# Key page gathers issued in pairs behind matmul pieces, and a new order of the first transfers

### What does this kernel compute?

```python
proj = x @ w_in                      # x: 1024 tokens x 1024, and 8 decode tokens
z, xbc, dt, q, k, v, gates = jnp.split(proj, IN_SPLITS, axis=-1)
xbc, conv_state = causal_dwconv(xbc, conv_prev, conv_w, conv_b)   # xs, B, C
dt = jax.nn.softplus(dt + dt_bias)
y, h_last = ssd_scan(xs_h, dt, a, bm, cm, h0)
...
k_past = gather_pages(cache_k, page_table)   # 8 sequences x 16 pages x 128 keys
v_past = gather_pages(cache_v, page_table)
attn_out = attend(q, k, v, sb_logit_bias) @ w_attn_br
x = layer_norm(ALPHA * x + mixed @ w_out, ...)
hid = jnp.square(jax.nn.relu(x @ w_up))
x = layer_norm(ALPHA * x + hid @ w_down, ...)
```

### What was edited?

The first transfers come in another order: x's first tile in two parts, wdt after the second tile of x, each second weight half one tile later. The second tile of x is split (xh, xl) in halves like the first. The dt steps of the first two tiles run behind the second k step of U_B. U_B+2 and U_B+3 now raise s_piece in the middle of each piece, and the key pages are gathered in eight pairs: the first behind U_B+1 as before, six behind a piece each, the last right behind the seventh; the value pages count on from there.

```diff
+        def x_landed(k):
+            return s_x[k], 32 if k == KT - 1 else 16
+        def x_parts(k):
+            return ((0, XHALF), (XHALF, NT)) if k < 2 else ((0, NT),)
+        def x_split(k, n):
+            return 2 * k + n + 1 if k < 2 else k + 3
...
-            sp.dma_start(wdt, wdt_in).then_inc(s_w[0], 16)
             load_half(0, 0)
             for k in range(KT):
-                if 1 <= k <= 2:
-                    load_half(k - 1, 1)
-                sp.dma_start(xin[k], x_in[:, k, :]).then_inc(s_x[k], 16)
                 if k == 0:
+                    sp.dma_start(xin[0][:, 0:XHALF], x_in[:, 0, 0:XHALF]).then_inc(s_x[KT - 1], 16)
+                    sp.dma_start(xin[0][:, XHALF:NT], x_in[:, 0, XHALF:NT]).then_inc(s_x[0], 16)
                     load_half(1, 0)
+                else:
+                    if k == KT - 1:
+                        sp.wait_ge(s_x[k], 16)
+                    sp.dma_start(xin[k], x_in[:, k, :]).then_inc(s_x[k], 16)
+                if k == 1:
+                    sp.dma_start(wdt, wdt_in).then_inc(s_w[0], 16)
+                if 2 <= k <= 3:
+                    load_half(k - 2, 1)
...
-            pe.wait_ge(s_w[0], 16)
...
             for k in range(KT):
-                pe.wait_ge(s_x[k], 16)
-                op = dt_step(k)
-                if k == KT - 1:
-                    op.then_inc(s_unit, 1)
+                if k >= 2:
+                    pe.wait_ge(*x_landed(k))
+                    op = dt_step(k)
+                    if k == KT - 1:
+                        op.then_inc(s_unit, 1)
                 pe.wait_ge(s_wl, 1 + 2 * (k >= FIRST))
                 for n in range(3):
-                    pe.wait_ge(s_xl, k + 2 if k or n else 1)
+                    pe.wait_ge(s_xl, x_split(k, min(n, 1)))
                     op = k_step(U_B, 3, k, n)
+                if k == 1:
+                    pe.wait_ge(s_w[0], 16)
+                    dt_step(0)
+                    dt_step(1)
...
-            all_tokens(U_B + 2, 3, [lambda i: turn_b(0) if i == 2 * KT + 2 else None])
+            all_tokens(U_B + 2, 3, [lambda i: turn_b(0) if i == 2 * KT + 2 else None], pages=True)
...
-            all_tokens(U_B + 3, 0, [lambda i: turn_b(1) if i == 2 * KT else None])
+            all_tokens(U_B + 3, 0, [lambda i: turn_b(1) if i == 2 * KT else None], pages=True)
...
             pool.wait_ge(s_unit, U_B + 2)
-            for n in range(3):
-                key_pages(n)
+            key_pages(0)
             keep_tail(1, 17)
-            for n in range(3, 7):
-                key_pages(n)
+            for n in range(4):
+                pool.wait_ge(s_piece, n + 1)
+                key_pages(1 + n)
             keep_tail(2, 18)
+            for n in range(4, 6):
+                pool.wait_ge(s_piece, n + 1)
+                key_pages(1 + n)
             key_pages(7)
...
-                pool.wait_ge(s_piece, n + 1)
+                pool.wait_ge(s_piece, 6 + n + 1)
                 load_pages(cache_v, s_vpg, 2 * n, 2 * n + 2)
```

More of the change, by code:

```diff
@@ L810, in split_x @@
             def split_x(k):
-                act.wait_ge(s_x[k], 16)
-                for lo, hi in ((0, XHALF), (XHALF, NT)) if k == 0 else ((0, NT),):
+                for n, (lo, hi) in enumerate(x_parts(k)):
+                    act.wait_ge(*(x_landed(k) if k or n else (s_x[KT - 1], 16)))
                     nc.scalar.copy(xh[:, k, lo:hi], xin[k][:, lo:hi]).then_inc(s_xh, 1)
@@ L845, in _ @@
             for k in range(KT):
-                if 1 <= k <= 2:
-                    split_half(k - 1, 1)
                 split_x(k)
@@ L850, in _ @@
                     split_half(1, 0)
+                if 2 <= k <= 3:
+                    split_half(k - 2, 1)
             act.preload_act_table_set("natural_log_exp_and_others")
@@ L1138, in split_x @@
             def split_x(k):
-                for n, (lo, hi) in enumerate(((0, XHALF), (XHALF, NT)) if k == 0 else ((0, NT),)):
-                    dve.wait_ge(s_xh, k + 2 if k or n else 1)
+                for n, (lo, hi) in enumerate(x_parts(k)):
+                    dve.wait_ge(s_xh, x_split(k, n))
                     tt(xl[:, k, lo:hi], xin[k][:, lo:hi], xh[:, k, lo:hi].bitcast(F32), ALU.subtract).then_inc(s_xl, 1)
@@ L1562, in key_pages @@
                 load_pages(cache_k, s_kpg, 2 * n, 2 * n + 2)
-            pool.wait_ge(s_xl, KT + 1)
+            pool.wait_ge(s_xl, KT + 2)
             pool.wait_ge(s_unit, U_DT + 1)
```

### Where does the old version spend its time?

How to read it: one execution, slowest core, us unless ns; L and a number is a source line. 1 busy time by engine, 2 the same in 40 slices (tenths; PEclk the granted TensorE clock), 3 DMA queues, 4 the chain that set the end, 5 groups by cost and what they waited for, 6 DMA issues and landing times.

```text
span 683.7 us, 12726 instructions; the slowest of 8 cores (672.1 to 683.7 us)
## 1 busy us (share of the span) xinstructions
PE 662.8 (97%) x5240; PEld 632.4 (92%) x5240; DVE 358.7 (52%) x553; ACT 305.4 (45%) x527; POOL 236.1 (35%) x328
## 2 busy tenths in 40 slices
PE   7996999999999999999999999999999999999994
PEld 5885998999989999999999999999999999999994
DVE  3464863125988887888878887875112042000013
ACT  4371423217686666678766667676110033110001
POOL 0053302423154665565455655553101122220011
PEclk9997999999999999999999999999999999999998
DMA  8662461328122212222222112227999998999820
GB/s 235 211 187 76 111 215 38 117 64 179 62 78 82 64 38 78 82 82 82 72 77 82 36 63 82 82 82 223 329 337 338 294 283 275 297 284 307 268 84 32
DMA packets 36553, 102.65 MB, mean 150 GB/s; under 512 B 4976, under 2 KB 12688, under 8 KB 36496
## 3 DMA queue, kind: packets, MB, share of 16 engines
q1 hardware_dynamic: 27472, 92.37, 42.6%
q10 hardware_dynamic: 6912, 4.20, 3.1%
q0 software_dynamic: 2112, 5.27, 2.7%
HBM read 98.83 MB, written 2.99 MB: 149 GB/s over the span
## 4 chain that ended last, share of the span: by engine, by line
PE 92%; DVE 2%; ACT 2%; DMA 1%; issue 1%; SPq 0%; DVEq 0%
PE PS L730 29%; PE PS L398 14%; PE PS L400 13%; PE PS L399 13%; PE PS L437 7%; PE PS L443 5%; PE PS L650 4%; PE PS L636 2%; PE PS L619 2%; DMA work<-x 1%; PE PS L599 1%; ACT work L800 1%; PE PS L519 1%; PE PS L601 1%; PE PS L424 1%
## 5 line engine op out<-in xcount | busy, mean ns | idle before, releaser
L398 PE MATMUL PS<-xh,wh 128*128 128x342 f32 x576 | 192.0, 333 | 2.2 <-DVE xl L1141 1.8
L400 PE MATMUL PS<-xh,wl 128*128 128x342 f32 x576 | 185.0, 321 | 4.2 <-issue 4.2
L399 PE MATMUL PS<-xl,wh 128*128 128x342 f32 x576 | 184.8, 321 | 0.4 <-issue 0.3
L800 ACT ACTIVATE work<-work 128x1024 f32<-128x1024 f32 (+5 forms) x82 | 77.4, 946 | 128.9 <-DVE work L1361 71.0
L398 PEld LDWEIGHTS PS<-xh,wh 128*128 128x128 f32 x576 | 109.1, 189 | 17.5 <-issue 17.4
L400 PEld LDWEIGHTS PS<-xh,wl 128*128 128x128 f32 x576 | 109.2, 190 | 4.6 <-issue 4.6
L399 PEld LDWEIGHTS PS<-xl,wh 128*128 128x128 f32 x576 | 109.4, 190 | 0.0
L1167 DVE SCALAR_TENSOR_TENSOR xs<-raw,convp_sb,xs 128x1028 f32<-128x1028 f32 x60 | 82.8, 1379 | 2.1
L1520 DVE SCALAR_TENSOR_TENSOR work<-work,PS 128x129 f32<-128x129 f32 x8 | 2.3, 290 | 101.0 <-PE PS L730 101.0
L437 PE MATMUL PS<-xo,ring 128*128 128x129 f32 (+1 forms) x448 | 53.6, 275 | 0.0
L437 PEld LDWEIGHTS PS<-xo,ring 128*128 128x128 f32 x448 | 51.9, 191 | 0.4 <-issue 0.4
(11 more groups left out here) (233 smaller groups left out, 1143.8 us busy)
## 6 DMA issues: line engine op xcount, KB each, us to landing
ring<-w SPq DMA_DIRECT2D x90, 512.0 KB, 5.5
late<-w SPq DMA_DIRECT2D x72, 512.0 KB, 6.1
work<-x SPq DMA_DIRECT2D x4, 513.0 KB, 10.3
big<-x SPq DMA_DIRECT2D x4, 513.0 KB, 13.1
big<-cum_scr ACTq DMA_DIRECT2D x16, 128.0 KB, 3.4
ring<-w SPq DMA_DIRECT2D x4, 256.0 KB, 5.6
kT_v<-h ACTq DMA_DIRECT2D x16, 64.0 KB, 3.2
hl<-hlast POOLq DMA_DIRECT2D x16, 64.0 KB, 5.0
```

The costliest lines, as they stand in the source:

```text
L398: mm(out, w_hi, hi, start=start, stop=False)
L399: mm(out, w_hi, lo, start=False, stop=False)
L400: return mm(out, w_lo, hi, start=False, stop=stop)
L800: return nc.scalar.activation(out, in_, f, **kw)
```

### How long did it take before?

| | before |
|---|---|
| time, median of 3 runs | 686.28 us (684.6 to 686.95) |
| the profiled execution: time, span | 685.46 us, 683.7 us (core 5) |
| spans of cores 0 to 3 | 674.1, 673.9, 672.1, 673.6 us |
| spans of cores 4 to 7 | 682.1, 683.7, 677.7, 679.4 us |
| mean granted TensorE clock, cores 0 to 3 | 0.996, 0.996, 0.997, 0.993 |
| mean granted TensorE clock, cores 4 to 7 | 0.988, 0.988, 0.994, 0.994 |
| PE busy, PEld busy | 662.8 us (97%), 632.4 us (92%) |
| DVE, ACT, POOL busy | 358.7, 305.4, 236.1 us |
| chain of waits: PE, DVE, ACT, DMA | 92%, 2%, 2%, 1% |

### What was expected?

The prediction took TensorE, busy for 97% of the span, to bound the kernel. It summed 683.7 - 9.6 (stall) - 1.5 (start) = 672.6 us span, plus 1.8 = 674.4 us, and predicted 674.5 us, range 670.5 to 682.

### Faster or slower?

Run time went down by 1.1%.

| | before | after |
|---|---|---|
| time, median of 6 runs each | 686.2 us (684.6 to 689.63) | 679.62 us (677.69 to 680.14) |
| the profiled execution: time, span | 685.46 us, 683.7 us (core 5) | 679.83 us, 677.7 us (core 3) |
| spans of cores 0 to 3 | 674.1, 673.9, 672.1, 673.6 | 674.5, 670.6, 673.6, 677.7 us |
| spans of cores 4 to 7 | 682.1, 683.7, 677.7, 679.4 | 676.2, 675.0, 673.0, 677.4 us |
| PE busy | 662.8 us (97%) | 660.9 us (98%) |

The ratio is 0.9894 (95% interval 0.987 to 0.9919): 1.1% faster, clear of the noise though under 2%, and just over half of what was forecast. Ratios of the experiments are to the kernel before, run beside them.

What follows compares the result with a forecast made beforehand.

Steps and rivals of the forecast that it cites:

- the stall of 9.6 us: Core 5, 50 to 60 us: TensorE busy 4.49 of 10 us; the change should remove most of the 9.6 us.
- pairs with a pause between them: Key gathers at 50 to 60 us: issued like the value gathers, they should remove most of the 9.6 us.
- Late instruction delivery behind the gathers: TensorE on core 5, 50 to 60 us: instructions arriving late behind GpSimd's key gathers explain idling without a semaphore wait.
- The start's 1.5 us: Kernel start: reordered transfers and halved splits bring both first k steps forward, giving back 1.5 us.
- a longer pause before the first k step that lowers the clock: Kernel start: part of the strongest opposite case, about 689 us in all; slower was given 0.07.
- The sum: Whole span: 683.7 - 9.6 - 1.5 = 672.6 us, plus 1.8 us between span and time: 674.4 us.

### Why was the prediction right in direction and too large?

**The main cause.** The change is faster because it breaks up fourteen key page gathers that GpSimd issued in a row. With them in a row, TensorE on three or four cores of one die starts a pass of products only every 0.6 to 1 us instead of every 0.16 us (on the worst core a product only every 1.5 to 2.6 us), beginning about 9 to 18 us into the row and mostly until 2 to 5 us after its last gather's issue, and that made those cores up to 9.6 us longer. With the gathers' part of the change alone the kernel took 680.24 us, a ratio of 0.9938 (0.9919 to 0.9957) to the kernel before; with the start's part alone 685.59 us, a ratio of 1.0004 (0.9978 to 1.003). The two parts together took 679.62 us.

**That the stall of 9.6 us would go: right, for a partly wrong reason.** It went on every core. But the prediction gave as its reason pairs with a pause between them, as the value gathers have. The trace shows eight gathers in a row, between a pause of 4.7 us and a break of 1.9 us. Without any piece count, with only two breaks (GpSimd's small tail copies, the first of which waits for ScalarE), the kernel took 679.43 us (0.9914, 0.989 to 0.9938). In one trace each, rows of eight or fewer stalled no core in five kernels; rows of ten to fourteen stalled three or four cores of eight in six. So a break in the row was needed, and pacing each pair was not.

**"Late instruction delivery behind the gathers": not supported.** This was the step from "issue" (TensorE idle with no semaphore to wait for) to a mechanism, and the trace of the kernel before speaks against it. Core 5, stalled from 49 to 61 us, moved no instruction packet at all between 36.5 and 64.5 us. The 16 KB instruction packet that core 0 moved near 57.0 us moved near 65.9 us on the stalled core 5, 4.4 and 5.2 us ahead of the same turn of a tile (61.44 and 71.15 us): it followed TensorE's progress, and TensorE was back at its pace at 61.4 us, before it came. In the DMA queues

```profile
q8 instruction: 1, 0.02, 2.0%
```

is all that core 5 shows for instructions between 64 and 68 us. Bytes aren't the reason either: with gathers of a quarter of the bytes the stall stayed. What links GpSimd's row of gathers to TensorE's issue stays open: whether writing the descriptors, the issue or the landing counts wasn't separated. Why one die has it is open too; which one went with the chip, cores 0 to 3 on one and cores 4 to 7 on the others, in the kernel before as in its variants.

**The start's 1.5 us: failed, it gave nothing that shows.** The forecast had both first k steps come forward, since the small dt weight (wdt) left the front and the second tile came earlier, and it put x's first tile coming in two transfers at no cost. Only the first third of the first k step came forward. The rest waited for the second half of the tile: on core 5 it was ready at 11.9 us, where before the first half was ready at 10.3 and the second at 10.8 us. As a mean of the eight cores ScalarE could begin to split the tile's last part at 10.0 us, before the change at 9.2 us. With the tile whole again and wdt still behind it was 8.4 us: wdt gave 0.8 us and the two transfers took 1.6 us. With the tile whole the first k step began at 9.3 to 10.5 us, but the kernel's time didn't differ (679.21 us, ratio 0.9915, 0.9894 to 0.9936), as the next weight half then arrived last. No run shows why two halves land so much later. The Trainium skill, DMA: Bandwidth & Descriptors, section Why small descriptors are slow (HBM only), states a fixed overhead of a few cycles per packet on trn2. The trace's median packet times agree in direction and are too small to be the reason: 84 ns for 2,048 bytes and 160 ns for 4,104 bytes, so two halves cost 8 ns more than a whole row. TensorE's wait grew to 3.8 us on core 3, and its granted clock was 0.78 over 9 to 15 us; before it was 0.76 there, so on this core that loss isn't new. On cores 0, 2 and 7 it is: their granted clock over 9 to 20 us fell from 1.00 to 0.84. The forecast had named this, a longer pause before the first k step that lowers the clock, among the risks.

**Not foreseen: the gathers' later end.** Their last three are issued from 65 to 70 us, together with the loads of the query and key weights. DMA issues of core 3 between 67 and 75 us, first after the change, then before:

```profile
issues: line engine op xcount, KB each, median us to landing
ring<-w SPq DMA_DIRECT2D x4, 512.0 KB, 6.2
```

```profile
issues: line engine op xcount, KB each, median us to landing
ring<-w SPq DMA_DIRECT2D x4, 512.0 KB, 5.4
```

Before the change a weight took 5.1 to 5.4 us to land on the four cores that load there, after it 5.5 to 7.1 us on the eight. ScalarE could start on core 3's first key weight at 81.25 us instead of 78.55, and TensorE waits for that weight's split, as the timeline of core 3 shows:

```profile
81.25 1.04 ACT L830 CAST wh<-ring 128x1024 fp32r<-128x1024 f32 x1 [2.53 <-DMA ring<-w]
82.33 1.22 DVE L1158 TENSOR_TENSOR wl<-ring,wh 128x1024 fp32r<-128x1024 f32 x1 [1.74 <-ACT wh L830]
83.70 0.39 PE L416 MATMUL PS<-xh,wh 128*128 128x342 f32 x1 [1.93 <-DVE wl L1158]
```

That wait was 0 to 0.5 us before and is 0.4 to 1.9 us now (none on core 1). That it comes of the gathers' later end is argued from the timing, and one comparison bears it out: two more variants of the kernel before moved only its early or only its late gathers back, and on their cores 0 to 3 the last gathers also ended at 69 to 71 us; these cores waited 0.5 to 1.8 us although three cores of the other die stalled. So eight cores that now load at once aren't needed for it. And on cores 3 and 7, where it was longest, the clock dropped to half for a while behind it: from the key unit's start to the first turned page 7.5 us instead of 5.9.

**The sum.** The prediction counted 683.7 - 9.6 - 1.5 = 672.6 us for the slowest core. It came out at 677.7. The stalled core 5 gave back 8.7 us of the 9.6 (683.7 to 675.0), but the slowest core was now another one, and the sum took those to end at 674.1 less the start's gain. On that core (3) against its own span before, 673.6: 1.1 us at the start, 1.6 more of waiting for the key weight, 1.6 of half clock behind it make 4.3, against 4.1 measured. So removing the stall brought the stalled cores level with the others, and those, the new slowest, had become longer themselves.

### What carries over to other kernels?

A stretch in which TensorE idles on "issue" and starts its products four to six times slower than elsewhere is worth looking at beside GpSimd's queue: if a long row of indirect gathers runs there, break it by anything that GpSimd waits for anyway. When a fix moves transfers later, look at what they then share the queues with. And compare against the cores that never had the fault: their span, not the repaired core's, is the floor, and a change that lengthens them gives part of the gain back.

### What did the runs show of the hardware?

- GpSimd's indirect gathers, one each 1.2 to 1.3 us, ten or more in a row, slowed TensorE's issue to one pass per 0.6 to 1 us and more on three or four cores of one die, never on both dies in one traced execution. It was on cores 4 to 7 in four traces and on cores 0 to 3 in two, which ran on another chip. ScalarE and VectorE ran what they had at their usual durations (an activation of 128x1028 in 1.06 us, a split of a weight in 1.23 us).
- Two earlier gathers, a row of eight and, 1.8 us later, a row of six, or six early, 3.3 us of pause and then shorter rows with breaks of 0.7 to 0.8 us, did not start it on any core. Where exactly between eight and ten the danger begins, or whether it is the number or the pause, wasn't measured.
- The stall doesn't need bandwidth, nor a lowered clock: it was there at 79 GB/s, a DMA share of 0.28 and a granted clock of 1.00.
- Weight loads of 512 KB landed in 5.5 to 7.1 us instead of 5.1 to 5.4 with one to three gathers of 128 KB beside them. The Trainium skill, DMA: Bandwidth & Descriptors, section SWDGE vs HWDGE vs iDMA, states that each DMA engine round-robins between the queue that GpSimd fills and those of the hardware path; the later landing agrees with that.
- In the first microseconds of an eight-core start packets take longer: 3 to 6 us after the first one, those of 4,104 bytes took 0.34 to 0.47 us on the mean of each core before the change, where the median from 6 us on is 0.16 us. A row of x in two transfers of half a row had its last part 1.6 us later than in one transfer.
